# A hybrid decoder layer on eight cores: light weight blocks read as plain f32, a ring of 8 pieces, context through the ring

## The chip, the cores and the metric

One Trainium2 chip, all 8 cores, one launch. The time is that of the slowest core in microseconds of the device; the figures shown are medians of a few executions. No core talks to another: four groups of 64 tokens times two halves of the output columns make eight independent programs of one text.

## The reference, cut to what matters

256 tokens, D = 2048, everything float32.

```python
h = _rms(x, norm1_g); proj = h @ w_in
# proj is cut into conv_bg, conv_cg, conv_v, fq, fk, fv, f_logit, mq, gate_logit
y_conv = conv_bg * _causal_dwconv(conv_cg * conv_v, conv_w);  o_conv = y_conv @ w_conv_out
log_f = log_sigmoid(f_logit + b_f)
o_fox = _forgetting_attention(_rms(fq, fox_q_g), _rms(fk, fox_k_g), fv, log_f) @ w_fox_out
o_mem = _memory_attention(mq, mem, mem_norm_g, w_mem_kv, mem_q_g, mem_k_g) @ w_mem_out
g = sigmoid(gate_logit)
merged = g[:, :, 0] * o_conv + g[:, :, 1] * o_fox + g[:, :, 2] * o_mem
x = x + merged @ w_out
h2 = _rms(x, norm2_g)
x = x + square(relu(h2 @ w_up)) @ w_down
```

The causal convolution has three taps, so a core needs two tokens ahead of its own 64 for conv_cg and conv_v: the halo, 66 rows. Keys and values of both attentions need all 256 tokens (of x, or of mem).

## The kernel before, in words

**The stream.** A core reads all the weights it needs once, as N = 256 pieces of 1 MiB (`in_w`), each four k-slices of 128 x 512. `SLOTS` (L63 to L71) is the order of the pieces, and every engine's program is one loop over slots n with the same table. A block of 512 columns has four pieces (`proj` two, `down` sixteen). Kinds: `mk, mv, fk, fv` are HEAVY (keys and values of mem and x, all 256 tokens, two accumulator banks); `cc, cv` are the conv blocks with halo; `cb, mq, fq, gate, proj` are light blocks of the 64 own tokens; `wo, up, down` are the blocks at the end (`DIRECT`). `stream_order` lays a heavy piece among the others about every 3.7 slots; the last heavy piece is slot 121, `proj` ends at 143.

**SP** issues one DMA a piece into a ring of `RING` = 6 buffers `raw`; the DMA of piece n waits until PE has used piece n - 6 (L377, L384). It also loads the tokens of mem and x in eight quarters of 512 KiB into two buffers `ctx_raw` (L361 to L368), each after the quarter two before it is done (`ctx_ready`). The pieces of `FINE` (the first and the last six) come as four DMAs, and each quarter is waited for by itself.

**Splitting.** A piece ahead of `wo` is split for exact products: ACT copies each half to `whi` in fp32r (L415, 4 buffers), DVE subtracts it from `raw` to get `wlo` (L646), in slot n itself. PE waits for `lo_ready` (L969). The own tokens are split too: `own_parts` holds high and low part side by side, so one light k-slice is two matmuls with 128 weight columns (L1017, L1018), whose two rows a token are added when the block is turned (`fold`). A halo k-slice is three matmuls (L984 to L986), a heavy one six (L977 to L979). `DIRECT` blocks aren't split: L1013 multiplies `raw` as plain f32 with 64 weight columns, even k into the upper, odd k into the lower 64 rows of the bank; `fold2` adds them. The trace records such a product as two matmuls.

**What becomes of a block.** ACT evacuates the bank into one of three `stage` buffers with the scale of the norm (L458) at `EVAC_AT`, PE turns it (L1038, L1036, or L1034 for keys) at `TURN_AT`, ACT or DVE takes it at `TAKE_AT`. Evacuation stands three slots behind the block's last piece, taking three behind the turn. Keys are normed on the way (`key_...`), queries by `norm_sums`. The attention is six units (`UNIT_AT`): scores at slot s, DVE's maximum at s + 2, ACT's exponential at s + 4, turning at s + 6, values at s + 9, output at s + 12. `context_square`, `context_sums`, `context_hi` and `context_lo` norm and split the tokens of mem and x. PE adds up the context sums at `MEM_SUM` = slot 14 (L1054) and `X_SUM` = 64. `f_events` make the forget gates.

**What sets the order.** Each engine works its own queue in the order in which the loop writes it; a wait stops all that is behind it. The tables are computed from `SLOTS` by the rules at L121 to L179.

Of the kernel before, what the change touches and what calls it, by code (L numbers as in the profile page):

```python
# [22 lines left out]
P = 128  # L23
# [22 lines left out]
RING, HI_RING, STAGES = 6, 4, 3  # L46
# [5 lines left out]
FIRST_LIGHT = ([("cc", 0), ("cc", 1), ("cv", 0), ("cv", 1), ("cb", 0), ("cb", 1), ("mq", 0), ("mq", 1)]  # L52
# [24 lines left out]
N = len(SLOTS)  # L77
ORDER = sorted({what for what, _ in SLOTS}, key=lambda what: max(n for n in range(N) if SLOTS[n][0] == what))
# [6 lines left out]
FINE = [0] + list(range(N - 6, N))  # L85
DIRECT = ("wo", "up", "down")
WHOLE = [n for n in range(N) if SLOTS[n][0][0] in DIRECT]
SPLIT_FINE = [n for n in FINE if n not in WHOLE]


def halves_up_to(n, h):

    return HALVES * sum(m not in FINE and m not in WHOLE for m in range(n)) + h + 1


def uses(n, h=HALVES - 1):

    return HALVES * n + h + 1
# [5 lines left out]


# [10 lines left out]

QUARTERS = KT // PK  # L121
CTX_AT = [2, 5, 3 + RING + 1, 6 + RING + 1]
for q in range(QUARTERS):
    CTX_AT.append(max(SLOTS.index((("mv", 1), q)) + 3, CTX_AT[-2] + RING + 1))
OWN_SUM, MEM_SUM, X_SUM = 1, CTX_AT[QUARTERS - 1] + 1, CTX_AT[-1] + 1
F_SLOT = X_SUM + 8

NORM_AT, EVAC_AT, TURN_AT, TAKE_AT = [], [], [], []

TAKE_LATER = {("proj", 10): 2, ("proj", 11): 1}  # L130

EVAC_LATER = {("proj", 11): 2}
for g, (b, t) in enumerate(GROUPS):
    kind = ORDER[b][0]
    evac = END[b] + (1 if kind in DIRECT else EVAC_LATER.get(ORDER[b], 3))
    if kind in ("mk", "fk"):
        evac = max(evac, (MEM_SUM if kind == "mk" else X_SUM) + 5)
    if g >= STAGES:
        evac = max(evac, TURN_AT[g - STAGES] + 2)
    turn = max(evac + (5 if b in KEYS else 0), TAKE_AT[g - 2] if g >= 2 else 0, TURN_AT[-1] if g else 0)  # L140
    take = turn + (0 if kind in DIRECT else TAKE_LATER.get(ORDER[b], 3))
    if g in NORMS:
        take = max(take, NORM_AT[-1] + 8 if NORM_AT else 0, F_SLOT + 12 if kind == "fq" else 0)
        NORM_AT.append(take)
    EVAC_AT.append(evac)
    TURN_AT.append(turn)
    TAKE_AT.append(take)
E_WO, E_UP = END[AT["wo", 3]], END[AT["up", 0]]
EVACUATED_AT = [EVAC_AT[GR[bt]] if bt in GR else END[bt[0]] + 3 for bt in EVACS]
# [4 lines left out]
UNITS, UNIT_SLOTS, UNIT_STEP = 6, 12, 7  # L154
# [14 lines left out]
for u in range(UNITS):  # L169
    k, q, v, _ = unit_blocks(u)  # L170
    at = max(TAKE_AT[GR[k, 1]], NORM_AT[NORMS.index(GR[q, 0])] + 6, EVACUATED_AT[EV[v, 1]] - 9,
# [26 lines left out]
C_FOLD2 = C_FOLD + T  # L198
C_ALL = C_FOLD2 + T
# [9 lines left out]
def build(nc, t_in, out):  # L209
    ctx = ExitStack()  # L210
    with ctx:
# [53 lines left out]

        own_tmp = keys[:].rearrange("p k m -> p (k m)")[:, 0:KT * TH].rearrange("p (k m) -> p k m", k=KT)
# [6 lines left out]
        wf_parts = o_fox[:].rearrange("p c m -> p (c m)")[:, 0:2 * FH * KT + P]  # L273
# [17 lines left out]
        ident, fold, fold2 = col[:, C_ID:C_ID + P], col[:, C_FOLD:C_FOLD + T], col[:, C_FOLD2:C_FOLD2 + T]  # L291
# [23 lines left out]
        col_landed, late_landed, own_landed = sem("col_landed"), sem("late_landed"), sem("own_landed")  # L315
        ctx_landed = [sem(f"ctx_landed{i}") for i in range(2)]
# [3 lines left out]
        own_gained, own_hi, own_ready, own_squared = (sem("own_gained"), sem("own_hi"), sem("own_ready"),  # L320
# [943 lines left out]
```

## Time and profile before

| what | value |
|---|---|
| median of 3 executions | 862.45 us (860.3 to 863.32) |
| profiled execution | 861.18 us |
| its span on the slowest core (7) | 859.7 us; all cores 850.6 to 859.7 |
| PE busy | 727.3 us (85%), 3316 matmuls |
| DVE busy, ACT busy | 443.1 us (52%), 417.3 us (49%) |
| DMA | 274.63 MB, mean 319 GB/s |
| granted TensorE clock, mean of each core | 0.988 to 0.998 |

A busy engine is one with an instruction in it. PE's matmuls overlap (one of 0.39 us starts each 0.23 us), so for PE's pace one reads the starts in the order of time. Shares are means: here the program has a first part with all the side work, up to about 510 us, and a second part of plain products.

### The profile page before, as it was taken

Reading aid. Unit: us, or ns where it says so; the run is one execution under the profiler, and the core shown is the slowest. Engines: PE = TensorE matmul, PEld = TensorE weight load, DVE = VectorE, ACT = ScalarE, POOL = GpSimd, SP = SyncE. Lnnn points to the kernel's source line nnn. Section 1 sums busy time; section 2 is a strip of 40 time slices with the busy share of each in tenths; the row PEclk is TensorE's granted clock in tenths of the full one; section 3 lists DMA queues with packets and bytes.
Section 4 is the critical chain, followed back from the end, with each engine's and each line's share of the span. In section 5 each row is a group of like instructions: output and inputs, shape, how many; then the busy total and the mean of one; then the engine's idle time right before and its main releaser. Section 6 shows DMA issues by size and latency. Waiting matters only on the chain.

```text
span 859.7 us, 10606 instructions; the slowest of 8 cores (850.6 to 859.7 us)
## 1 busy us (share of the span) xinstructions
PE 727.3 (85%) x3316; PEld 461.9 (54%) x3316; DVE 443.1 (52%) x555; ACT 417.3 (49%) x563; POOL 0.2 (0%) x4
## 2 busy tenths in 40 slices
PE   4799998999799999999999898677767776776667
PEld 2467786887678888877787663222222222221222
DVE  4898779798979688897688871110000000000000
ACT  3866778869878598898779750010000000000000
POOL 0000000000000000000000000000000000000000
PEclk9899999999899999999999999999999999999999
DMA  8999999999878799989879999999999999999996
GB/s 248 325 315 298 345 334 342 332 299 309 276 283 280 272 322 334 330 313 334 290 292 310 337 347 347 333 341 350 345 327 342 346 343 328 343 343 351 325 334 216
DMA packets 41814, 274.63 MB, mean 319 GB/s; under 512 B 4640, under 2 KB 5024, under 8 KB 9888
## 3 DMA queue, kind: packets, MB, share of 16 engines
q1 hardware_dynamic: 41760, 273.95, 94.5%
q8 instruction: 29, 0.48, 0.2%
q14 instruction: 25, 0.20, 0.1%
HBM read 273.67 MB, written 0.26 MB: 319 GB/s over the span
## 4 chain that ended last, share of the span: by engine, by line
PE 49%; DMA 41%; DVE 4%; ACT 3%; issue 2%; SPq 1%; DVEq 0%; ACTq 0%
DMA raw<-in_w 41%; PE bank L1017 8%; PE bank L1018 7%; PE bank L977 6%; PE bank L978 6%; PE bank L979 6%; PE bank L1013 5%; DVE wlo L646 3%; PE bank L1038 2%; ACT whi L415 1%; PE bank L984 1%; PE bank L985 1%; PE bank L986 1%; PE bank L1124 1%; SPq L380 1%
## 5 line engine op out<-in xcount | busy, mean ns | idle before, releaser
L646 DVE TENSOR_TENSOR wlo<-raw,whi 128x1024 fp32r<-128x1024 f32 x286 | 334.3, 1219 | 52.7 <-ACT whi L415 50.2
L415 ACT ACTIVATE whi<-raw 128x1024 fp32r<-128x1024 f32 x286 | 285.3, 1056 | 65.4 <-DMA raw<-in_w 62.8
L1013 PE MATMUL bank<-raw,h 128*64 128x512 f32 x512 | 124.0, 602 | 56.0 <-DMA raw<-in_w 55.9
L1017 PE MATMUL bank<-whi,own_parts 128*128 128x512 f32 x288 | 117.2, 407 | 6.7 <-DVE wlo L646 6.7
L458 ACT ACTIVATE stage<-bank,sm 128x512 f32<-128x512 f32 (+1 forms) x46 | 31.7, 689 | 184.0 <-PE bank L1013 177.8
L1018 PE MATMUL bank<-wlo,own_parts 128*128 128x512 f32 x288 | 113.8, 395 | 0.0
L977 PE MATMUL bank<-whi,parts 128*128 128x512 f32 x256 | 102.8, 402 | 4.5 <-DVE wlo L646 4.3
L1013 PEld LDWEIGHTS bank<-raw,h 128*64 128x64 f32 x512 | 36.0, 136 | 130.7 <-issue 130.3
L978 PE MATMUL bank<-whi,parts 128*128 128x512 f32 x256 | 101.5, 397 | 0.0
L979 PE MATMUL bank<-wlo,parts 128*128 128x512 f32 x256 | 101.2, 395 | 0.0
L793 DVE TENSOR_SCALAR merge_tmp<-bank 128x256 f32<-128x256 f32 x16 | 6.8, 424 | 179.0 <-PE bank L1038 179.0
L1013 PE MATMUL bank<-raw,acts 128*64 128x512 f32 x256 | 68.3, 611 | 28.6 <-DMA raw<-in_w 28.6
L458 ACT ACTIVATE stage<-bank 128x512 f32<-128x512 f32 x18 | 10.5, 585 | 145.1 <-PE bank L1013 142.6
L1017 PEld LDWEIGHTS bank<-whi,own_parts 128*128 128x128 f32 x288 | 54.4, 189 | 23.8 <-issue 12.6
L1038 PEld LDWEIGHTS bank<-col,stage 128*128 128x128 f32 x416 | 52.9, 193 | 23.5 <-issue 21.3
L1018 PEld LDWEIGHTS bank<-wlo,own_parts 128*128 128x128 f32 x288 | 54.5, 189 | 10.9
L1013 PEld LDWEIGHTS bank<-raw,acts 128*64 128x64 f32 x256 | 19.6, 136 | 75.0 <-issue 74.9
L977 PEld LDWEIGHTS bank<-whi,parts 128*128 128x128 f32 x256 | 49.1, 192 | 16.8 <-issue 6.4
L1038 PE MATMUL bank<-col,stage 128*128 128x64 f32 x416 | 54.9, 276 | 1.0 <-ACT stage L458 1.0
L979 PEld LDWEIGHTS bank<-wlo,parts 128*128 128x128 f32 x256 | 49.1, 192 | 10.7
L978 PEld LDWEIGHTS bank<-whi,parts 128*128 128x128 f32 x256 | 49.0, 192 | 9.8
L797 DVE TENSOR_TENSOR out_sb<-bank,x 128x256 f32<-128x256 f32 x2 | 0.9, 426 | 93.5 <-PE bank L1038 93.5
(153 smaller groups left out, 561.3 us busy)
## 6 DMA issues: line engine op xcount, KB each, us to landing
raw<-in_w SPq DMA_DIRECT2D x249, 1024.0 KB, 12.4
raw<-in_w SPq DMA_DIRECT2D x28, 256.0 KB, 13.9
ctx_raw<-in_mem_t SPq DMA_DIRECT2D x4, 512.0 KB, 10.0
ctx_raw<-in_x_t SPq DMA_DIRECT2D x4, 512.0 KB, 8.6
own_raw<-in_own_t SPq DMA_DIRECT2D x1, 528.0 KB, 5.3
late<-in_late SPq DMA_DIRECT2D x1, 256.0 KB, 10.9
out<-out_sb SPq DMA_DIRECT2D x2, 128.0 KB, 5.5
col<-in_col SPq DMA_DIRECT2D x1, 235.0 KB, 2.7
```

The source lines that it names most:

```text
L380: sp.dma_start(raw[:, n % RING, s], w_stream[n][:, s]).then_inc(fine_landed[n][kk], 16)
L415: act.activation(whi[:, n % HI_RING, s], raw[:, n % RING, s], ACT.Copy).then_inc(hi_ready, 1)
L458: act.activation(dst, acc(b, t)[0:rows, :], ACT.Copy, scale=scale).then_inc(evacuated, 1)
L646: dve.tensor_tensor(lo[:, s], src[:, s], hi[:, s].bitcast(F32), ALU.subtract).then_inc(lo_ready, 1)
L977: pe.matmul(acc(b, t), ctx_parts[:, 1, k, s], hi[:, kk, :], start=first, stop=False)
L978: pe.matmul(acc(b, t), ctx_parts[:, 0, k, s], hi[:, kk, :], start=False, stop=False)
L979: ins = pe.matmul(acc(b, t), ctx_parts[:, 0, k, s], lo[:, kk, :], start=False, stop=last)
L984: pe.matmul(dst, own_parts[:, k, 1:2 * TH:2], hi[:, kk, :], start=first, stop=False)
L1013: ins = pe.matmul(acc(b, 0)[T * side:T * (side + 1), :], lhs, raw[:, n % RING, COLS * kk:COLS * (kk + 1)], start=k < 2, stop=k >= last_k - 1)
L1017: pe.matmul(acc(b, 0), lhs, hi[:, kk, :], start=first, stop=False)
L1018: ins = pe.matmul(acc(b, 0), lhs, lo[:, kk, :], start=False, stop=last)
L1038: ins = pe.matmul(turn_bank(g)[:, T * c:T * (c + 1)], src, fold2 if kind in DIRECT else fold, start=True, stop=True)
```

## The change

1. **Light blocks as plain f32.** `cb, mq, fq, gate, proj` are multiplied like the `DIRECT` blocks, by the same line, from `raw`, with `own_g` (the own tokens times the gain, not split), `y`, `o_mem` and `o_fox` as plain f32. Only `cc, cv` and HEAVY are split (`SPLIT`, 48 pieces where there were 144). The low parts of `y`, `o_mem` and `o_fox` are no longer made.
2. **Ring.** 8 buffers `raw` instead of 6, 3 `whi` instead of 4, counted over split pieces alone. The split of piece n + 3 (`LEAD`) stands in slot n.
3. **Context through the ring.** The tokens of mem and x are four pieces of the stream (`ctx`, slots 1, 4, 54, 63), N = 260. `ctx_raw` is gone. The DMA into a buffer that held context waits for `ctx_ready`.
4. **The tables.** Conv blocks come as cb, cc, cv; the first heavy piece is slot 5 in both, and the last is slot 124. Evacuation stands in the block's last slot, the turn and the taking one slot later; attention steps lie at s, s + 1, s + 2, s + 3, s + 4; `MEM_SUM` is slot 6, `X_SUM` 65. A key block is turned four slots behind its evacuation. Only the last two pieces (and the first) are `FINE`.

```diff
-RING, HI_RING, STAGES = 6, 4, 3
+RING, HI_RING, STAGES, LEAD = 8, 3, 3, 3
...
+    slots.insert(1, (("ctx", 0), 0))
+    slots.insert(4, (("ctx", 0), 1))
+    slots.insert(slots.index((("mv", 1), 1)) + 1, (("ctx", 1), 0))
+    slots.insert(slots.index((("mv", 1), 3)) + 1, (("ctx", 1), 1))
...
-FIRST_HEAVY, HEAVY_STEP, HEAVY_GAP = 5, 3.7, 1.5
+FIRST_HEAVY, HEAVY_STEP, HEAVY_GAP = 3, 3.75, 1.5
...
-FINE = [0] + list(range(N - 6, N))
+FINE = [0] + list(range(N - 2, N))
+SPLIT_KINDS = ("cc", "cv") + HEAVY
+SPLIT = [n for n in range(N) if SLOTS[n][0][0] in SPLIT_KINDS]
...
+OWN_SUM, MEM_SUM, X_SUM = 2, CTX_AT[QUARTERS - 1] + 1, CTX_AT[-1] + 1
...
+    turn = max(evac + (4 if b in KEYS else 1), TAKE_AT[g - 2] if g >= 2 else 0, TURN_AT[-1] if g else 0)
+    take = turn
...
+            def wait_for_room(n, h):
+                if n < RING:
+                    return
+                m = n - RING
+                if m in CTX:
+                    sp.wait_ge(ctx_ready, 2 * (CTX.index(m) + 1))
+                else:
+                    sp.wait_ge(used, uses(m, h))
...
             def split_hi(n):
-                if n in WHOLE:
-                    return
+                at = SPLIT.index(n)
+                act.wait_ge(landed[n % RING], 16 * landings(n))
                 for h in range(HALVES):
...
+                    if at >= HI_RING:
+                        act.wait_ge(used, uses(SPLIT[at - HI_RING], h))
...
             for n in range(LAST_SLOT + 1):
-                if n < N:
-                    split_hi(n)
+                if n + LEAD in SPLIT:
+                    split_hi(n + LEAD)
...
-                        lhs = own_parts[:, k, 2 * HALO:2 * TH]
-                    if kind in DIRECT:
-                        side = k % 2
-                        ins = pe.matmul(acc(b, 0)[T * side:T * (side + 1), :], lhs,
-                                        raw[:, n % RING, COLS * kk:COLS * (kk + 1)], start=k < 2, stop=k >= last_k - 1)
-                        used_up(kk, ins)
-                        continue
-                    pe.matmul(acc(b, 0), lhs, hi[:, kk, :], start=first, stop=False)
-                    ins = pe.matmul(acc(b, 0), lhs, lo[:, kk, :], start=False, stop=last)
+                        if b == 0 and k in (0, KT // 2):
+                            pe.wait_ge(own_ready, 1 + (k > 0))
+                        lhs = own_g[:, k, HALO:TH]
+                    side = k % 2
+                    ins = pe.matmul(acc(b, 0)[T * side:T * (side + 1), :], lhs,
+                                    raw[:, n % RING, COLS * kk:COLS * (kk + 1)], start=k < 2, stop=k >= last_k - 1)
```

PE at a light block that is turned, amid the gates, before. The names: `own_parts`, `whi` and `wlo` are the split forms, `stage` the evacuated block, `parts` the split context.

```order
L1017 MATMUL bank<-whi,own_parts 128x512 [waits lo_ready]
L1018 MATMUL bank<-wlo,own_parts 128x512
L1017 MATMUL bank<-whi,own_parts 128x512
L1018 MATMUL bank<-wlo,own_parts 128x512
L1038 MATMUL bank<-col,stage 128x64 [waits evacuated,act_took]
L1038 MATMUL bank<-col,stage 128x64 x3
L977 MATMUL bank<-whi,parts 128x512 [waits lo_ready,ctx_ready]
```

PE at such a place in the changed kernel (L981 is the plain f32 product, L1002 the turn, L942 the first heavy product):

```order
L1002 MATMUL bank<-col,stage 128x64 [waits evacuated,act_took]
L1002 MATMUL bank<-col,stage 128x64 x3
L981 MATMUL bank<-raw,own_g 64x512 [waits evacuated,landed3]
L981 MATMUL bank<-raw,own_g 64x512 x3
L981 MATMUL bank<-raw,own_g 64x512 [waits landed4]
L981 MATMUL bank<-raw,own_g 64x512 x3
L942 MATMUL bank<-whi,parts 128x512 [waits lo_ready,ctx_ready]
```

A light piece is four products instead of eight, and it waits for the landing alone.

DVE at the start, before: the first context quarter is summed among the splits of halo pieces, and no PE instruction needs the four sums until slot 14.

```order
L646 TENSOR_TENSOR wlo<-raw,whi 128x1024 [waits hi_ready]
L674 TENSOR_REDUCE ss_part<-ctx_sq 128x256 [waits ctx_squared]
L646 TENSOR_TENSOR wlo<-raw,whi 128x1024 [waits hi_ready] x2
L662 RECIPROCAL sm<-sm 128x2 [waits root_ready]
```

DVE at the start of the changed kernel, from the first split (piece 5) to the fourth sum, which PE needs in slot 6:

```order
L623 TENSOR_TENSOR wlo<-raw,whi 128x1024 [waits hi_ready] x2
L652 TENSOR_REDUCE ss_part<-ctx_sq 128x256 [waits ctx_squared]
...
L640 RECIPROCAL sm<-sm 128x2 [waits dve_step,root_ready]
...
L623 TENSOR_TENSOR wlo<-raw,whi 128x1024 [waits hi_ready] x2
L652 TENSOR_REDUCE ss_part<-ctx_sq 128x256 [waits ctx_squared]
L663 SCALAR_TENSOR_TENSOR parts<-raw,col,parts 128x256 [waits ctx_hi]
L663 SCALAR_TENSOR_TENSOR parts<-raw,col,parts 128x256 x3
L623 TENSOR_TENSOR wlo<-raw,whi 128x1024 [waits hi_ready] x2
L652 TENSOR_REDUCE ss_part<-ctx_sq 128x256 [waits ctx_squared]
```

The sums moved ahead of nearly all halo pieces, with three splits between them. SP's queue there, in the changed kernel; the two rows with `ctx_ready` are the pieces of slots 9 and 12:

```order
L380 DMA raw<-in_w 128x2048 x7
L380 DMA raw<-in_w 128x2048 [waits used]
L380 DMA raw<-in_w 128x2048 [waits ctx_ready]
L380 DMA raw<-in_w 128x2048 [waits used] x2
L380 DMA raw<-in_w 128x2048 [waits ctx_ready]
```

Before, only the small context loads had that wait at this place, behind pieces that were issued. Now weight pieces have it.

## Rows read from the trace of the kernel before

**Rows 1.** The page: the span, and busy us, share, instructions.

```profile
span 859.7 us, 10606 instructions; the slowest of 8 cores (850.6 to 859.7 us)
PE 727.3 (85%) x3316; PEld 461.9 (54%) x3316; DVE 443.1 (52%) x555; ACT 417.3 (49%) x563; POOL 0.2 (0%) x4
```

**Rows 2.** Stretches: us, busy us of each engine, PE clock, DMA share, GB/s.

```profile
0.00:56.00 56.00, 37.31 (x140) 24.10 (x141) 39.20 (x52) 35.57 (x48) 0.20 (x4) 0.94 0.95 292
56.00:220.00 164.00, 160.09 (x746) 124.62 (x745) 137.47 (x162) 128.25 (x174) 0.00 (x0) 1.00 0.99 322
220.00:240.00 20.00, 15.32 (x52) 11.82 (x51) 19.48 (x28) 15.11 (x21) 0.00 (x0) 0.74 0.74 273
240.00:447.50 207.50, 207.50 (x995) 167.16 (x994) 168.44 (x196) 172.40 (x236) 0.00 (x0) 1.00 0.88 305
447.50:510.00 62.50, 57.71 (x294) 44.79 (x293) 53.03 (x60) 49.24 (x62) 0.00 (x0) 1.00 0.98 330
510.00:840.00 330.00, 235.15 (x1054) 85.19 (x1054) 25.11 (x61) 16.10 (x24) 0.00 (x0) 0.99 1.00 339
840.00:860.00 20.00, 14.20 (x45) 4.22 (x42) 0.42 (x1) 0.60 (x1) 0.00 (x0) 1.00 0.60 209
```

**Rows 3.** Waits of PE, 56 to 447.5 us: total, times, longest.

```profile
PE bank L1017 <- DVE wlo L646: 6.7, 4, 2.6
PE bank L977 <- DVE wlo L646: 1.7, 1, 1.7
```

**Rows 4.** PE in order of time: start us, us; a heavy piece, light pieces, a turn.

```profile
254.22 0.48 PE L977 MATMUL bank<-whi,parts 128*128 128x512 f32 x1
...
259.80 0.40 PE L1017 MATMUL bank<-whi,own_parts 128*128 128x512 f32 x1
260.03 0.39 PE L1018 MATMUL bank<-wlo,own_parts 128*128 128x512 f32 x1
...
261.62 1.00 PE L1038 MATMUL bank<-col,stage 128*128 128x64 f32 x8
262.44 0.47 PE L1017 MATMUL bank<-whi,own_parts 128*128 128x512 f32 x1
```

**Rows 5.** PE in order of time: first products of slots 9 and 10.

```profile
56.02 0.40 PE L984 MATMUL bank<-whi,own_parts 128*66 128x512 f32 x1
...
58.81 0.39 PE L984 MATMUL bank<-whi,own_parts 128*66 128x512 f32 x1
```

**Rows 6.** PE in order of time: plain f32 pieces and turns of `wo`.

```profile
511.06 1.94 PE L1013 MATMUL bank<-raw,merged 128*64 128x512 f32 x8
512.93 1.10 PE L1038 MATMUL bank<-col,stage 128*128 128x64 f32 x8
513.96 1.94 PE L1013 MATMUL bank<-raw,merged 128*64 128x512 f32 x8
...
516.87 3.65 PE L1013 MATMUL bank<-raw,merged 128*64 128x512 f32 x16
```

**Rows 7.** ACT in order of time at the start: splits of pieces 2 and 5.

```profile
20.98 2.00 ACT L415 ACTIVATE whi<-raw 128x1024 fp32r<-128x1024 f32 x2 [4.48 <-DMA raw<-in_w]
...
31.26 2.01 ACT L415 ACTIVATE whi<-raw 128x1024 fp32r<-128x1024 f32 x2 [1.84 <-DMA raw<-in_w]
```

**Rows 8.** Groups by shape, ACT and DVE: busy us, mean ns, idle before.

```profile
L415 ACT ACTIVATE whi<-raw 128x1024 fp32r<-128x1024 f32 x286 | 285.3, 1056 | 65.4 <-DMA raw<-in_w 62.8 <-PE bank L979 1.8 <-PE bank L1018 0.5
...
L646 DVE TENSOR_TENSOR wlo<-raw,whi 128x1024 fp32r<-128x1024 f32 x286 | 334.3, 1219 | 52.7 <-ACT whi L415 50.2 <-DVE norm_sq L658 0.7 <-DVE merged L780 0.5
L674 DVE TENSOR_REDUCE ss_part<-ctx_sq 128x256 f32<-128x1024 f32 x8 | 16.0, 2001 | 0.0
L683 DVE SCALAR_TENSOR_TENSOR parts<-ctx_raw,col,parts 128x256 fp32r<-128x256 f32 x32 | 13.3, 477 | 0.0
```

**Rows 9.** PE in order of time: the last products and the last turn.

```profile
844.58 10.29 PE L1013 MATMUL bank<-raw,acts 128*64 128x512 f32 x30 [1.37 <-DMA raw<-in_w]
855.86 1.08 PE L1038 MATMUL bank<-col,stage 128*128 128x64 f32 x8 [1.00 <-ACT stage L458]
```

More of the change, by code:

```diff
@@ L82, with splits_up_to @@
 END = [SLOTS.index((what, pieces(what[0]) - 1)) for what in ORDER]
-FINE = [0] + list(range(N - 6, N))
[L86 to L93, printed above, removed]
+FINE = [0] + list(range(N - 2, N))
+SPLIT_KINDS = ("cc", "cv") + HEAVY
+SPLIT = [n for n in range(N) if SLOTS[n][0][0] in SPLIT_KINDS]
+def splits_up_to(n, h):
+    return HALVES * SPLIT.index(n) + h + 1
 def uses(n, h=HALVES - 1):
-    return HALVES * n + h + 1
+    return HALVES * (n - sum(c < n for c in CTX)) + h + 1
 def landings(n):
@@ L121 @@
 QUARTERS = KT // PK
[L122 to L133, printed above, removed]
-    kind = ORDER[b][0]
[L135 to L141, printed above, removed]
+CTX_AT = [CTX[j // 2] + j % 2 for j in range(2 * QUARTERS)]
@@ new lines @@
+OWN_SUM, MEM_SUM, X_SUM = 2, CTX_AT[QUARTERS - 1] + 1, CTX_AT[-1] + 1
+F_SLOT = X_SUM + 4
+NORM_AT, EVACUATED_AT, TURN_AT, TAKE_AT = [], [], [], []
+for b, t in EVACS:
+    kind = ORDER[b][0]
+    evac = max(END[b], OWN_SUM + 2)
+    if kind in HEAVY:
+        evac = max(evac, (MEM_SUM if kind[0] == "m" else X_SUM) + 2)
+    if (b, t) in GR and GR[b, t] >= STAGES:
+        evac = max(evac, TURN_AT[GR[b, t] - STAGES] + 1)
+    if EVACUATED_AT:
+        evac = max(evac, EVACUATED_AT[-1])
+    EVACUATED_AT.append(evac)
+    if (b, t) not in GR:
+        continue
+    g = GR[b, t]
+    turn = max(evac + (4 if b in KEYS else 1), TAKE_AT[g - 2] if g >= 2 else 0, TURN_AT[-1] if g else 0)
+    take = turn
@@ L142 @@
     if g in NORMS:
-        take = max(take, NORM_AT[-1] + 8 if NORM_AT else 0, F_SLOT + 12 if kind == "fq" else 0)
+        take = max(take, NORM_AT[-1] + 5 if NORM_AT else 0, F_SLOT + 12 if kind == "fq" else 0)
         NORM_AT.append(take)
-    EVAC_AT.append(evac)
     TURN_AT.append(turn)
     TAKE_AT.append(take)
-E_WO, E_UP = END[AT["wo", 3]], END[AT["up", 0]]
-EVACUATED_AT = [EVAC_AT[GR[bt]] if bt in GR else END[bt[0]] + 3 for bt in EVACS]
+E_WO = END[AT["wo", 3]]
+EVAC_AT = [EVACUATED_AT[EV[bt]] for bt in GROUPS]
@@ L982, in products @@
                     if kind in ("cc", "cv"):
+                        if kind == "cc" and c == 0 and k == 0:
+                            pe.wait_ge(own_split, 2)
                         dst = acc(b, 0)[0:TH, :]
@@ L1044, in squares_of_own @@
                 for i in range(2):
-                    ins = pe.matmul(norm_bank[:, 2 * i:2 * i + 2], ss_part[:, i, 0:P], ones[:, 0:2], start=True,
+                    ins = pe.matmul(norm_bank[:, 2 * i:2 * i + 2], ss_own[:, i], ones[:, 0:2], start=True,
                                     stop=True)
@@ L1157, in _ @@
             pe.wait_ge(col_landed, 16)
-            pe.wait_ge(own_ready, 2)
             for n in range(LAST_SLOT + 1):
-                if n < N:
+                if n < N and n not in CTX:
                     products(n)
@@ L1174, in _ @@
                         turn(g)
+                for i, at in enumerate(NORM_AT):
+                    if n == at + 1:
+                        norm_sums(i)
                 if n == E_WO + 2:
```

314 lines of the change are left out of this document (136 added, 178 removed).

## The prediction

> **What bounds the kernel now.** I read four views in this order: the totals, the stretches with DMA share and rate, PE's waits, and PE's instructions in order of time. The totals [rows 1] show PE 85% busy, but that is a mean over two different halves. The stretches [rows 2] part them. From 510 to 840 us the DMA share is 1.00 at 339 GB/s, and PE is busy 235 of 330 us: the weight stream alone sets the pace, one piece of 1,048,576 bytes every 3.09 us. From 240 to 447.5 us PE is busy 207.5 of 207.5 us, and the DMA share falls to 0.88 (305 GB/s): here PE sets the pace, and a full ring holds the stream back. From 56 to 220 us both are nearly full. DVE and ACT are busy 78 to 84% in these stretches, yet all waits of PE for a piece to be split, from 56 to 447.5 us, come to 8.4 us [rows 3]. So 95 splits fewer free two engines that hardly hold anybody up. What counts is PE's time up to the last heavy piece (it ends at 447.5), how many bytes are in by then, and the rest of the stream at 339 GB/s.
>
> **PE's price of each kind of piece** (start to start, at the full clock). Heavy: 254.22 to 259.80 is 5.58 us, with a slow first step; 24 matmuls at 0.227 are 5.45 [rows 4]. A halo piece (cc, cv): 56.02 to 58.81, 2.79 us [rows 5]. A light piece as it is: 259.80 to 261.62, 1.82, and 1.86 with its usual step of 0.232 [rows 4]. A plain f32 piece is not shown in this part of the program, but the later blocks run by the same line with the same shapes [rows 6]: eight records take 1.94 us and sixteen 3.65, so a further piece in a row adds 1.71; from a piece to a turn after it are 1.87 (511.06 to 512.93), and from that turn to the next piece 1.03 (512.93 to 513.96), where a turn before took 0.82 (261.62 to 262.44) [rows 4]. So the f32 piece costs 1.71 to 1.76 in a row, and each change to other work some 0.2 more. Between slot 9 and the last heavy piece the changed order has 69 light pieces in 39 such rows, with 17 turns of light blocks: 69 x 1.76 + 39 x 0.2 + 17 x 0.1 = 131 us, or 1.90 each. Bounds: 69 x 1.71 = 118, and 69 x 2.0 = 138. **The f32 reading therefore saves PE nothing; my value is 0.04 us a piece above the split form.**
>
> The f32 product is two records of 0.43 us, and two products, on the upper and the lower half of the output rows, run side by side. The Trainium skill (FP8 and Floating Point Precision, TensorE Precision Notes) says that true FP32 takes four passes through the array. That speaks against the change: four products of 512 columns with four passes at 2.4 GHz would be 3.41 us, an estimate from that page, against 1.86 for the split. By that rule without pairing the sum would be 107 us higher; the rows above show the pairing.
>
> **The start.** Before, slot 9 of the stream starts on PE at 56.02 [rows 5]. The pieces until then are 7 halo pieces and 2 heavy ones, 30 us of work; now they are 4 light, 1 halo and 2 heavy ones, 21 us. The stream limits this part: piece 5 is split from 31.26 on, right after ACT waited for it [rows 7], with about as many bytes ahead of it as now, so the first heavy product can run from 33 to 39. Then PE meets a new wait: at slot 6 (it was slot 14) it needs all four context sums. DVE's order has these behind one another after ACT's first half of piece 5 (32.3 us): three pieces split in both halves at 2.4 us, three sums at 2.0, two context remainders at 4 x 0.48 = 1.9, and 1.5 for the small chain of the own scale [rows 8]: 7.2 + 6.0 + 3.8 + 1.5 = 18.5, so 50.8; as parts of the first split overlap ACT I take 49. PE waits 39 to 49. What is queued behind: slots 7 and 8, the first turn, and on SP the piece of slot 12, which waits for the same context (ctx_ready), so the stream pauses too. After it PE does 1.7 (sums), 2.8, 0.8 and 5.5: slot 9 starts at **60**, bounds 56 (the pieces land earlier than I think) and 64.
>
> **From slot 9 to the last heavy piece.** Before: 447.5 - 56.0 = 391.5 us. Of this 30 heavy pieces are 163.5, 9 halo pieces 25.1, 74 light ones 137.6; 65.3 remain. Of these, 8.4 are waits for splits [rows 3], and 5.2 the clock, which shows 0.74 from 220 to 240 [rows 2], so part of that stretch ran at 1.2 GHz. That leaves 51.7 for turns, attention and norms. Now: 163.5 + 15 x 2.79 = 41.9 + 131 + 50.0 (one pair of context sums lies before slot 9 now) = 386.4. The waits for splits should go, since a split begins three slots ahead, and a slot is 1.8 us at least, against 1.06 + 2 x 1.22 for a split [rows 8]. New waits take their place, as turns, attention steps and evacuations now follow within one slot instead of three to six: ACT evacuates a block at its last slot and PE turns it one slot later, with 1.8 us between them for a 0.7 us evacuation. I take 4 us for them and the clock together; bounds 0 and 25. The last heavy piece then ends at 60 + 386.4 + 4 = **450** against 447.5.
>
> **The rest of the stream.** Before, from 447.5 on, 62.5 us at 330, 330 at 339 and 20 at 209 GB/s are 20.6 + 111.9 + 4.2 = 136.7 MB [rows 2]. When the last heavy piece ends, 134 pieces follow it before and 135 now. The ring lets 8 instead of 6 be in flight or landed, so 137.7 + 1.05 - 2.10 = 135.7 MB remain by pieces, 1 MB less than before, which is 3.1 us; held against the count of issues (127 then, 132 now) it is the same. Hidden: the freed ACT and DVE time. The context bytes (4.2 MB) are the same in either form, now as 4 pieces of the ring. The tail: PE ends about 3 us behind the stream now, since the last six pieces wait for each quarter by itself: 30 records in 10.29 us are 0.69 us a product [rows 9]. With two such pieces it is 1 to 2 us behind: 2 us gained. SP has 16 fine issues fewer there: 1 us.
>
> **Sum:** 859.7 + 2.5 (last heavy piece later) - 3.1 (ring) - 3 (tail) = 856.1 us of span. I give the better rate of the stretch from 447.5 to 510 (330, where 339 was possible, 1.7 us) half its worth, 0.8: 855.3. The profiled execution took 861.18 with a span of 859.7; the median shown is 862.45. So 855.3 + 1.5 = 856.8 beside that run and **858.0** beside the median. A measurement of this kernel tells 0.3%, 2.6 us, from no change.
>
> **Rivals.** (A) *The sum holds:* 851 to 864, chance 0.50; of it 0.27 lies below 859.9 and 0.23 within 0.3%. (B) *PE's stretch shortens:* the f32 pieces follow one another at 1.71 with nothing lost at the changes (-13 us), the first context wait is short (-4), no new waits (-4). For it: DVE and ACT each lose 190 of 286 half splits, 232 and 201 us of work [rows 8], so everything they owe PE comes at once. Against it: the rows of turns beside f32 pieces. With about two thirds of this: 844 to 848, chance 0.18. (C) *The tight order costs more than the slack it replaces (slower):* place: PE's turn one slot behind the block's last product. ACT does its queue in order: ahead of the evacuation at slot n stands the split of piece n + 3, which waits for that piece's landing; behind it the taking of the turned block, PE's attention steps and DVE's. Where the stream is less than three pieces ahead, PE waits for a landing at each turn. 29 turns, each some 0.8 us late, are 23 us: 873 to 882. It decides from 0.2 us a turn on, since that eats the gain of 5 us. For it: from 56 to 220 the DMA share is 0.99 [rows 2], so there is little lead there. Against it: the ring holds two pieces more. Chance 0.30. (D) *The products don't pair up,* as when each waits for its own quarter [rows 9]: 4 x 0.69 = 2.74 us a piece, 0.84 more on 69 pieces, 58 us: 915. Chance 0.02. By the skill's four passes (the same section) it would be the 107 us above, some 965; nothing in the rows bears that out.
>
> Chances: faster by over 0.3% 0.27 + 0.18 = 0.45; within 0.23; slower 0.32. The range holds A, most of B, and the near part of C: 845 to 875. A's own range, its bounds of start, clock and waits combined, is 850 to 866.
>
> **What would show it.** Right: the last heavy product ends near 450; a wait of PE near 10 us before the first context sums (L1017 of the changed file); f32 pieces of light blocks with 1.7 to 1.9 us between starts; DMA share 1.00 and 339 GB/s from there; ACT and DVE under 60% busy before that. Wrong: PE idle spread over many turns (C), or the last heavy piece well before 440 (B); a stream rate after it other than 339 would break the last term, and a clock of 0.5 after the early wait would add up to half of the time that it lasts.

## The result, and the profile after

| | before | changed |
|---|---|---|
| median | 862.18 us (4 executions, 860.3 to 863.32) | 881.5 and 880.17 us; ratio 1.022 [1.0185, 1.0253] |
| first product of slot 9 on PE | 56.7 us (core 2) | 62.4 us (core 2) |
| last product of the last heavy piece | 443.3 us | 468.9 us |
| end of the span | 859.1 us | 879.8 us |
| predicted | | 858.0 (845 to 875), faster 0.45, slower 0.32 |

The forecast was wrong in sign and outside its range: 23 us slower than forecast, 19 us slower than before. In four of six executions of the changed kernel, and in none of the four of the kernel before beside it, some or all of the cores showed a granted clock of 0.81 for long stretches and took 890 to 915 us; the table and the ratio leave these executions out, and below "even" cores are those that ran without it (mean clock 0.96 or more), here core 2 of the profiled execution.

Stretches of the changed kernel on core 2, columns as in [rows 2] (us, busy us of PE, PEld, DVE, ACT and POOL, PE clock, DMA share, GB/s):

```profile
0.00:60.00 60.00, 32.52 (x110) 19.19 (x111) 32.69 (x53) 25.14 (x40) 0.20 (x4) 0.80 0.83 261
60.00:220.00 160.00, 156.24 (x721) 100.61 (x720) 82.59 (x105) 84.46 (x121) 0.00 (x0) 0.99 0.93 303
220.00:240.00 20.00, 20.00 (x94) 10.70 (x93) 7.79 (x11) 7.10 (x12) 0.00 (x0) 1.00 0.97 300
240.00:450.00 210.00, 198.84 (x924) 118.91 (x925) 63.93 (x98) 86.32 (x144) 0.00 (x0) 0.96 0.91 300
450.00:510.00 60.00, 60.00 (x300) 30.11 (x298) 11.33 (x22) 16.67 (x29) 0.00 (x0) 1.00 0.95 315
510.00:840.00 330.00, 235.82 (x1072) 86.70 (x1068) 26.25 (x63) 17.86 (x27) 0.00 (x0) 0.99 1.00 339
840.00:880.00 40.00, 24.82 (x104) 8.24 (x104) 0.42 (x1) 0.60 (x1) 0.00 (x0) 0.97 0.78 264
sum 880.00, PE 728.24 PEld 374.46 DVE 225.00 ACT 238.14 POOL 0.20; mean PE 104.03 PEld 53.49 DVE 32.14 ACT 34.02 POOL 0.03
```

From 510 us on it is the same kernel as [rows 2]: 339 GB/s. The loss lies ahead of that. DVE and ACT are busy 225 and 238 us where they were 443 and 417 [rows 1], as the change meant, yet PE waits more. At 240 to 450 us it is busy 198.8 of 210 us, where it was 207.5 of 207.5 [rows 2], its clock is 0.96 instead of 1.00, and the stream takes in 300 instead of 305 GB/s. All its waits from 60 to 470 us (total, times, longest):

```profile
PE bank L1087 <- ACT prob_t L551: 4.1, 2, 2.5
PE bank L1039 <- ACT norm_sq L479: 4.0, 1, 4.0
PE bank L998 <- ACT stage L501: 2.4, 1, 2.4
PE bank L1000 <- ACT keys L457: 2.1, 2, 1.1
PE bank L1002 <- ACT stage L444: 1.3, 1, 1.3
PE bank L1002 <- ACT keys L457: 1.0, 1, 1.0
```

No wait for a split is left (they were 8.4 us, [rows 3]). In their place stand 14.9 us in eight waits, all for ACT, all at steps that now stand one slot behind what they need, or less: values of the attention (L1087), sums of a query norm (L1039), turns of keys (L998), of conv blocks (L1000) and of light blocks (L1002). The longest of them, in PE's order of time, and what stands behind it:

```profile
308.05 1.00 PE L1002 MATMUL bank<-col,stage 128*128 128x64 f32 x8
308.98 5.37 PE L981 MATMUL bank<-raw,own_g 128*64 128x512 f32 x24
318.34 1.19 PE L1039 MATMUL bank<-norm_sq,ones 128*128 128x256 f32 x2 [3.99 <-ACT norm_sq L479]
318.97 0.99 PE L942 MATMUL bank<-whi,parts 128*128 128x512 f32 x1
319.76 0.63 PE L943 MATMUL bank<-whi,parts 128*128 128x512 f32 x1
320.19 0.63 PE L944 MATMUL bank<-wlo,parts 128*128 128x512 f32 x1
```

What ACT did in that time, in its order:

```profile
310.25 0.70 ACT L444 ACTIVATE stage<-bank,sm 128x512 f32<-128x512 f32 x1
310.82 2.02 ACT L400 ACTIVATE whi<-raw 128x1024 fp32r<-128x1024 f32 x2
315.84 1.28 ACT L490 ACT_TABLE_LOAD   x1 [3.00 <-DVE sm L702]
317.14 0.21 ACT L490 ACTIVATE sm<-sm 128x8 f32<-128x8 f32 x1
317.25 0.37 ACT L479 ACTIVATE norm_sq<-bank 128x256 f32<-128x256 f32 x1
```

The squares that PE needs (L479) take 0.37 us. They are taken in slot 81 of the loop, and ahead of them in ACT's queue stands a step of the same slot, the root of a key block's norm (L490): it waits 3.0 us for DVE, which itself first finishes a split, and then loads its table for 1.28 us. Nearly all the time that PE waits, ACT's queue is idle or loading.

The heavy products behind the wait start 0.43 us apart, at the full clock 0.227 [rows 4]: the clock had fallen to 0.5, 1.2 GHz. Each longer wait has such a stretch behind it. The four up to 470 us (the clock is the last number but two):

```profile
201.90:205.30 3.40, 3.40 (x9) 0.69 (x6) 0.61 (x2) 0.30 (x1) 0.00 (x0) 0.50 0.91 320
249.60:256.40 6.80, 6.80 (x25) 4.02 (x26) 5.83 (x8) 5.68 (x12) 0.00 (x0) 0.50 0.88 322
317.90:321.30 3.40, 2.96 (x7) 2.42 (x8) 0.95 (x5) 2.34 (x8) 0.00 (x0) 0.50 0.96 318
375.90:382.70 6.80, 5.87 (x17) 2.94 (x18) 2.07 (x2) 4.37 (x12) 0.00 (x0) 0.50 0.72 264
```

PE was busy 19.0 us in them, so they cost up to 9.5 us. These waits were of 1.6, 2.5, 4.0 and 2.4 us; behind the four others, of 1.3 us or less, no such stretch stands. The start, the f32 pieces, the last heavy product and the tail, in PE's order of time:

```profile
38.73 1.94 PE L981 MATMUL bank<-raw,own_g 128*64 128x512 f32 x8
48.13 3.55 PE L1017 MATMUL bank<-ones,ss_part 128*128 128x2 f32 x16 [7.46 <-DVE ss_part L652]
...
62.36 0.40 PE L951 MATMUL bank<-whi,own_parts 128*66 128x512 f32 x1
...
352.11 3.65 PE L981 MATMUL bank<-raw,own_g 128*64 128x512 f32 x16
355.70 0.50 PE L942 MATMUL bank<-whi,parts 128*128 128x512 f32 x1
...
468.94 0.39 PE L944 MATMUL bank<-wlo,parts 128*128 128x512 f32 x1
...
868.56 6.31 PE L981 MATMUL bank<-raw,acts 128*64 128x512 f32 x24 [1.39 <-DMA raw<-in_w]
875.87 1.08 PE L1002 MATMUL bank<-col,stage 128*128 128x64 f32 x8 [1.00 <-ACT stage L444]
```

PE waits for the context sums until 48.13 us (forecast 49), slot 9 starts at 62.36 (forecast 60), and two f32 pieces up to the next piece take 3.59 us, 1.79 each (forecast 1.71 to 1.76, and 0.2 per change). The last heavy product starts at 468.94, where 450 was forecast.

### The profile page after: what moved, and what is told of

Same layout as the page of the kernel before. It is cut to its first block, busy times and chain, and to the rows that moved or that the text cites. A ratio compares the mean times of both kernels' runs of the same rounds, so it can differ in the third digit from the quotient of the medians.

```text
span 914.5 us, 9455 instructions; the slowest of 8 cores (873.5 to 914.5 us)
## 1 busy us (share of the span) xinstructions
PE 770.1 (84%) x3316; PEld 398.5 (44%) x3316; DVE 225.1 (25%) x351; ACT 238.2 (26%) x371; POOL 0.2 (0%) x4
## 4 chain that ended last, share of the span: by engine, by line
PE 55%; DMA 38%; ACT 3%; issue 2%; DVE 1%; SPq 0%; ACTq 0%; DVEq 0%
DMA raw<-in_w 38%; PE bank L981 22%; PE bank L942 7%; PE bank L943 7%; PE bank L944 7%; PE bank L1002 3%; PE bank L951 2%; PE bank L952 2%; PE bank L953 2%; PE bank L1087 1%; PE bank L1017 1%; ACT whi L400 1%; ACT keys L457 1%; DVE wlo L623 1%; PE bank L1100 1%
## 5 line engine op out<-in xcount | busy, mean ns | idle before, releaser
L981 PE MATMUL bank<-raw,h 128*64 128x512 f32 x512 | 124.0, 602 | 58.3 <-DMA raw<-in_w 58.1
L981 PE MATMUL bank<-raw,own_g 128*64 128x512 f32 x576 | 159.3, 694 | 15.1 <-DMA raw<-in_w 15.1
L623 DVE TENSOR_TENSOR wlo<-raw,whi 128x1024 fp32r<-128x1024 f32 x96 | 114.8, 1223 | 174.4 <-ACT whi L400 173.7
L942 PE MATMUL bank<-whi,parts 128*128 128x512 f32 x256 | 112.1, 438 | 4.4 <-DVE wlo L623 4.4
L400 ACT ACTIVATE whi<-raw 128x1024 fp32r<-128x1024 f32 x96 | 98.0, 1059 | 54.2 <-DMA raw<-in_w 23.2
L943 PE MATMUL bank<-whi,parts 128*128 128x512 f32 x256 | 108.9, 425 | 0.0
L944 PE MATMUL bank<-wlo,parts 128*128 128x512 f32 x256 | 108.6, 424 | 0.0
L981 PEld LDWEIGHTS bank<-raw,h 128*64 128x64 f32 x512 | 36.6, 136 | 132.8 <-issue 132.7
L981 PE MATMUL bank<-raw,acts 128*64 128x512 f32 x256 | 63.3, 601 | 32.8 <-DMA raw<-in_w 32.8
L981 PEld LDWEIGHTS bank<-raw,own_g 128*64 128x64 f32 x576 | 43.6, 153 | 95.5 <-issue 93.5
L1002 PEld LDWEIGHTS bank<-col,stage 128*128 128x128 f32 x416 | 53.0, 198 | 39.4 <-issue 38.7
L942 PEld LDWEIGHTS bank<-whi,parts 128*128 128x128 f32 x256 | 54.2, 212 | 32.6 <-issue 22.1
L1002 PE MATMUL bank<-col,stage 128*128 128x64 f32 x416 | 58.6, 286 | 2.4 <-ACT stage L444 1.5
L944 PEld LDWEIGHTS bank<-wlo,parts 128*128 128x128 f32 x256 | 54.3, 212 | 11.4
L943 PEld LDWEIGHTS bank<-whi,parts 128*128 128x128 f32 x256 | 54.5, 213 | 10.0
L981 PEld LDWEIGHTS bank<-raw,acts 128*64 128x64 f32 x256 | 18.8, 136 | 75.8 <-issue 75.7
L981 PE MATMUL bank<-raw,merged 128*64 128x512 f32 x128 | 31.0, 602 | 14.3 <-DMA raw<-in_w 14.3
L951 PE MATMUL bank<-whi,own_parts 128*66 128x512 f32 x64 | 28.4, 444 | 0.0
L952 PE MATMUL bank<-whi,own_parts 128*66 128x512 f32 x64 | 28.1, 439 | 0.0
```

Of the source, the lines that this page charges most:

```text
L400: act.activation(whi[:, at % HI_RING, s], raw[:, n % RING, s], ACT.Copy).then_inc(hi_ready, 1)
L623: dve.tensor_tensor(wlo[:, n % RING, s], raw[:, n % RING, s], whi[:, at % HI_RING, s].bitcast(F32), ALU.subtract).then_inc(lo_ready, 1)
L942: pe.matmul(acc(b, t), ctx_parts[:, 1, k, s], hi[:, kk, :], start=first, stop=False)
L943: pe.matmul(acc(b, t), ctx_parts[:, 0, k, s], hi[:, kk, :], start=False, stop=False)
L944: ins = pe.matmul(acc(b, t), ctx_parts[:, 0, k, s], lo[:, kk, :], start=False, stop=last)
L951: pe.matmul(dst, own_parts[:, k, 1:2 * TH:2], hi[:, kk, :], start=first, stop=False)
```

## The experiments

**The light blocks alone.** The kernel before, and in it only the f32 reading; its ring of 6, its context buffers, its table of slots and its distances stay.

```diff
+PLAIN = DIRECT + ("cb", "mq", "fq", "gate", "proj")
-WHOLE = [n for n in range(N) if SLOTS[n][0][0] in DIRECT]
+WHOLE = [n for n in range(N) if SLOTS[n][0][0] in PLAIN]
...
-                        lhs = own_parts[:, k, 2 * HALO:2 * TH]
-                    if kind in DIRECT:
+                        lhs = own_g[:, k, HALO:TH]
+                    if kind in PLAIN:
```

I ran it twice, the second time on another chip and beside the spread-out version below.

> The kernel before with one part of the change alone: the light blocks (cb, mq, fq, gate, proj) are multiplied as plain f32 and are not split; ring of 6, context buffers, all tables as before. Theory T (the tight order costs the time, the f32 pieces are neutral): PE's price of a light piece is 1.7 to 1.95 us against 1.86, the 8 us of waits for splits shrink, so 855 to 866 us beside 862. Rival L (the f32 pieces themselves cost it): 875 to 885, with the last heavy piece ending 15 to 20 us after 447.

> The kernel before with the light blocks as plain f32 and nothing else, the same kernel as e1_light_alone, now beside the spread-out version of the changed kernel on one chip. Theory 1 (the f32 reading is the part of the change that gains, by freeing DVE and ACT at the start and at each split; ring, context and tables give nothing more once they are spread out): 0.988 to 0.993 of the kernel before, and within 0.3% of e10_all_apart_again. Rival (ring and context through the ring gain some 4 us of their own once nothing waits): e10 is 3 to 8 us faster than this one.

Measured: 0.9906 [0.9877, 0.9936] the first time, 0.989 [0.9875, 0.9906] the second (851.78 against 861.08 us). So the reading itself gains about 1%, more than theory T allowed, although a light piece costs PE about as much. Stretches, core 1 of the second run:

```profile
0.00:450.00 450.00, 430.00 (x2022) 260.98 (x2024) 192.37 (x281) 213.03 (x337) 0.20 (x4) 1.00 0.97 318
450.00:510.00 60.00, 52.39 (x270) 23.40 (x268) 7.98 (x19) 6.56 (x12) 0.00 (x0) 1.00 1.00 342
```

and all its waits of PE from 56 to 450 us:

```profile
PE bank L969 <- DVE parts L685: 0.9, 1, 0.9
```

The waits for splits are gone from this part and nothing stands in their place: the old distances give ACT three to six slots. The clock is 1.00 up to 450 us, where the kernel before had 0.74 from 220 to 240 [rows 2]. The last heavy product starts at 431.85 us on this core.

**The three short distances, each by itself.** The context sums (`MEM_SUM`) at slot 11 instead of 6; in the attention units PE's transposes at s + 4 and its values at s + 6; the blocks and norms one slot later.

```diff
-OWN_SUM, MEM_SUM, X_SUM = 2, CTX_AT[QUARTERS - 1] + 1, CTX_AT[-1] + 1
+OWN_SUM, MEM_SUM, X_SUM = 2, CTX_AT[QUARTERS - 1] + 6, CTX_AT[-1] + 1
```

> The changed kernel with PE's context sums of mem at slot 11 instead of 6. Theory T: the first context wait (7 to 8 us on PE before L1017) goes, and the chain at the start moves up: slot 9 starts some 6 us earlier, total 6 to 8 us less than 880, with the last heavy piece as much earlier. Rival S (the stream limits the start, since the piece of slot 12 waits for the context anyway): the wait moves to a landing, total within 2 us of 880.

```diff
-UNITS, UNIT_SLOTS, UNIT_STEP = 6, 5, 4
+UNITS, UNIT_SLOTS, UNIT_STEP = 6, 7, 4
...
-                    if n == s + 4:
+                    if n == s + 6:
                         pe.wait_ge(prob_taken, u + 1)
```

> The changed kernel with the attention steps further apart: PE turns the weights at s + 4 instead of s + 3, multiplies the values at s + 6 instead of s + 4, ACT follows. Theory T: the waits of PE for prob_t (4.1 us, the longest 2.5) and the drops to the lower clock after them go: 5 to 9 us less than 880. Rival L (the light pieces cost it, waits are a detail): within 3 us of 880.

```diff
+    slack = int(kind not in ("proj", "wo", "up", "down"))
-    evac = max(END[b], OWN_SUM + 2)
+    evac = max(END[b] + slack, OWN_SUM + 2)
...
-    turn = max(evac + (4 if b in KEYS else 1), TAKE_AT[g - 2] if g >= 2 else 0, TURN_AT[-1] if g else 0)
-    take = turn
+    turn = max(evac + (5 if b in KEYS else 1), TAKE_AT[g - 2] if g >= 2 else 0, TURN_AT[-1] if g else 0)
+    take = turn + slack
...
-                    if n == at + 1:
+                    if n == at + 2:
                         norm_sums(i)
```

> The changed kernel with slack of one slot more for every block ahead of proj: evacuation one slot after the last piece, turn one later (five for keys), taking one after the turn, norm steps one later each. Theory T: the waits of PE for ACT at turns and norms (some 11 us in all) and the clock drop behind the norm wait go: 8 to 14 us less than 880. Rival L: within 3 us of 880.

Measured on even cores: sums later 869 and 875 us (two cores in all), units apart 873 to 881 us in five executions, blocks and norms apart 857 and 858 us (two cores), against 873 to 880 us of the changed kernel. The first two gave less than I had expected (some 5 us instead of 6 to 8, nothing instead of 5 to 9), the third takes away 20 us, where I had expected 8 to 14. The units kernel starts slot 62 at 235.3 us, 2 us ahead of the changed kernel on the same core 5 (237.4), and its next heavy piece at 263.5 us, 3 us behind it (260.8). PE, core 5 of the units kernel, in between:

```profile
243.54 2.32 PE L981 MATMUL bank<-raw,own_g 128*64 128x512 f32 x10
250.85 3.33 PE L1017 MATMUL bank<-ones,ss_part 128*128 128x2 f32 x15 [4.99 <-DVE ss_part L652]
```

It now comes early to the sums of x's context and waits 5 us, and from 250 to 258 us its clock is 0.50. With blocks and norms apart (core 5, from 222 us on, where its clock is 1.00):

```profile
222.00:450.00 228.00, 228.00 (x1101) 136.87 (x1098) 82.77 (x126) 106.97 (x174) 0.00 (x0) 1.00 0.97 320
```

PE is busy throughout, the clock is 1.00, the stream has 320 GB/s where the changed kernel had 300.

**Norms and blocks parted, all three together, and a ring of 6.** These four ran on another chip, on which the kernel before took 868.4 us in its one execution at an even clock; so I compare times between the same slots as well. Two of them part the third distance: the steps of the query norms alone, and the blocks alone.

> The changed kernel with one more slot in the steps of the query norms alone (sums, root, scale); turns and evacuations stay tight. Theory 1 (each wait is paid once, with the clock that falls after it): the wait of 4.4 us before the norm sums at 311 us goes, and the half clock of 3.4 to 6.8 us behind it, so 6 to 8 us less than the changed kernel on cores of the same clock: 868 to 871 against 873 to 880. Rival (the turns hold the rest up anyway, a later wait grows by what this one gives): 873 to 880 as before.

> The changed kernel with one more slot for evacuation, turn and taking of the blocks (five for keys) alone; the norms stay tight. Theory 1 (each wait is paid once): the waits at the turns (2.8, 1.9, 1.3 and two of 0.7 above a normal step) go, the two before the values of the attention (2.2, 2.7) too, since units shift, and the half clock behind them: 12 to 15 us less, 861 to 866 us on cores with a clock of 0.97 or more; with e6_norms_apart's gain it adds up to the 20 us that e4_turns_apart gave. Rival (the norms are where it binds): under 5 us less, 870 to 876.

Their edits are the parts of the last diff: the norm steps (its last lines) alone, and `slack` and the keys alone. Norms apart: even cores 872 to 884 us, where I had expected 868 to 871, no clear gain. From the first product of slot 62 to that of slot 124, core 1 takes 217.9 us (240.2 to 458.2), the changed kernel 223.8 (239.8 to 463.6): the 6 us come. But ahead of that all four even cores have a wait that was not there before, and on two of them (0 and 5) the clock fell behind it, while it stayed at 1.00 on cores 1 and 4 (core 5, wait and stretch):

```profile
PE bank L1076 <- ACT prob L544: 2.8, 1, 2.8
```

```profile
200.00:214.00 14.00, 12.16 (x39) 8.26 (x40) 7.03 (x12) 6.63 (x10) 0.00 (x0) 0.53 0.72 229
```

Blocks apart: 866.3 us in the execution with even cores, the profiled one (cores 858.9 to 864.7), and 205.1 us from slot 62 to 124, 18.7 less than the changed kernel. All waits of PE from 60 to 470 us and the stretch, core 2:

```profile
PE bank L1001 <- ACT keys L458: 2.9, 1, 2.9
PE bank L1077 <- ACT prob L545: 0.5, 1, 0.5
```

```profile
60.00:450.00 390.00, 387.10 (x1831) 237.91 (x1831) 159.45 (x222) 185.88 (x287) 0.00 (x0) 1.00 0.97 318
```

The norm's wait vanishes too, though the norms stay tight. ACT's order shows why (core 2; L480 are the squares that PE needs, L491 is the root of the key block's norm):

```profile
303.36 0.38 ACT L480 ACTIVATE norm_sq<-bank 128x256 f32<-128x256 f32 x1 [0.32 <-PE bank L1003]
304.14 1.28 ACT L491 ACT_TABLE_LOAD   x1
```

The extra slot moves the key's root from slot 81 to 82, while this query block is still taken in slot 81, which another rule of the tables fixes. So the squares now stand ahead of the root and its table load, not behind them. One slot in a block's chain is worth 18 to 20 us. I had expected 12 to 15 us here and that the two parts add up to the 20; the blocks have it all.

> The changed kernel with all three distances given back: context sums at slot 11 instead of 6, attention units with two slots between transposes and values, and one more slot for evacuations, turns and norms. Theory 1 (the distances are what the change lost): cores whose mean granted clock is 0.97 or more take 850 to 856 us, that is e4_turns_apart (857 to 858 on such cores) less the 1 to 5 us that the late sums give, since units alone gave nothing. Rival (later sums only move the pause: SP's piece for slot 12 waits for the same context and then comes 5 slots later, so the stream stands longer): such cores stay at 857 to 862. A core that runs at the 0.81 level from 58 to 220 us takes some 21 us more under either.

> The changed kernel with sums, units, turns and norms spread out, as e5_all_apart. Theory 1: 0.988 to 0.993 of the kernel before on cores of a clock of 0.98 and more, the same as e9_light_again. Rival (ring and context gain of their own): 0.983 to 0.988.

Measured: 860.3 and 862.3 us beside 868.4 the first time (even cores 848 to 863 us, on the slower chip), and on the third chip 855.8 us, 0.9942 [0.993, 0.9955]. With the late sums slot 9 starts at 52 us instead of 62, and the whole is some 5 us faster than with the blocks apart. With all distances back the changed kernel beats the one before, yet it is 4 us slower than the f32 reading alone; I had forecast the two equal, with the rival that ring and context bring more, so both fell. Most of what remains is the start: on the third chip the eight cores take in 264 to 289 GB/s up to 60 us, with the f32 reading alone 293 to 311, a difference of some 20 GB/s or 1.2 MB, which at 339 GB/s is 3.5 us. The same on core 6 of the first run (the kernel before has 292 GB/s up to 56 us, [rows 2]):

```profile
0.00:60.00 60.00, 36.72 (x140) 21.47 (x141) 35.89 (x51) 28.64 (x42) 0.20 (x4) 0.91 0.85 259
60.00:450.00 390.00, 382.13 (x1804) 234.19 (x1804) 154.93 (x222) 181.42 (x284) 0.00 (x0) 0.99 0.95 320
```

I put this down to the context in the ring: its buffers are held until the context is normed, and weight pieces wait for them. No run takes the context out of the ring again, so that stays argued; a smaller ring tells how much hangs on it there.

```diff
-RING, HI_RING, STAGES, LEAD = 8, 3, 3, 3
+RING, HI_RING, STAGES, LEAD = 6, 3, 3, 3
```

> The changed kernel with a ring of 6 raw buffers instead of 8, nothing else. The prediction's term: two pieces less in flight or landed when the last heavy piece ends are 2.1 MB, at 339 GB/s some 3 to 6 us more, so 878 to 885 us on cores with a clock of 0.97 or more, against 873 to 880. Rival 1 (the ring's share is nothing, the stream is caught up by then): 873 to 880. Rival 2 (the ring carries the pauses of SP for the context as well): over 885.

Measured: 905.3 and 906.2 us at best, cores of 892 to 908 us at a clock of 0.96 and 0.97: some 25 us more than the changed kernel, of which the slower chip has 6. Rival 2 holds. Core 6, up to 60 us:

```profile
0.00:60.00 60.00, 27.70 (x87) 15.75 (x88) 29.88 (x47) 23.80 (x37) 0.20 (x4) 0.80 0.71 222
```

Slot 7 now waits for the first context buffer and is issued at 36.0 us. By 60 us 13.3 MB are in, against 15.7 MB in the changed kernel and 17.6 MB before (56 us at 292 and 4 at 322 GB/s). The 2.4 MB are 7 us of the stream at 339 GB/s; where the rest of the 19 us comes from stays open.

**Does a wait by itself bring the clock down?** The kernel with the blocks apart, and three pauses put in by hand, in which PE waits for POOL:

```diff
+PAUSES = (71, 1), (89, 3), (105, 7)
...
+            for n, count in PAUSES:
+                pool.wait_ge(used, uses(n - 1))
+                for _ in range(count):
+                    if done:
+                        pool.wait_ge(paused, done)
+                    pool.memset(scratch[:], 0.0).then_inc(paused, 1)
+                    done += 1
...
+                for i, (at, _) in enumerate(PAUSES):
+                    if n == at:
+                        pe.wait_ge(paused, sum(count for _, count in PAUSES[:i + 1]))
```

> e7_blocks_apart's kernel, whose PE waits for nothing from 113 to 463 us, with three pauses put in by hand: before slots 71, 89 and 105 PE waits for one, three and seven clears of an unused buffer on POOL, one after the other. Nothing else waits for them. Theory 1 (a wait of PE of a few us by itself lets the clock fall to one half, and so costs about its own length again): no drop after the pause of about 1 us; 3.4 to 6.8 us of half clock shortly after the ones of about 2.5 and 5 us, each of which costs another 1.7 to 3.4 us; the last heavy piece comes later than in e7_blocks_apart by the pauses' sum plus 3 to 7 us. Rival (the drops come from what the waits stand beside, such as the small transposes and the norm products, not from the pause): three pauses, no drop, and the last heavy piece later by the sum of the pauses alone.

Measured: the first pause was over while PE still did products of the forget gates, and stopped nobody. The other two, PE on core 6, and the stretch that begins within the longer one:

```profile
326.97 3.62 PE L996 MATMUL bank<-raw,own_g 128*64 128x512 f32 x15 [2.26 <-POOL scratch L917]
...
380.46 3.68 PE L996 MATMUL bank<-raw,own_g 128*64 128x512 f32 x8 [4.83 <-POOL scratch L917]
384.07 0.78 PE L957 MATMUL bank<-whi,parts 128*128 128x512 f32 x1
```

```profile
378.00:384.70 6.70, 4.24 (x10) 1.39 (x11) 4.63 (x7) 0.35 (x1) 1.85 (x4) 0.50 0.70 242
```

One f32 piece takes 3.61 us here, 1.71 to 1.76 at the full clock. The longer pause brought a stretch of 3.4 or 6.8 us at 0.5 on each of the four even cores, the shorter one on two of them (4 and 7), and none on cores 5 and 6. From the first product of slot 62 to that of slot 124 core 6 takes 214.6 us (234.8 to 449.4), blocks apart 205.1: 9.5 more for 7.4 us of pauses (2.4 and 5.0 above a usual step). On top of the pauses that is 2 us on cores 5 and 6, where the clock fell once, and 3.0 and 3.4 us on cores 4 and 7, where it fell twice. So theory 1 holds for the longer pause and half of the time for the shorter one, the rival falls, and the price is at the low end of the 3 to 7 us that I had said, or below it.

**The tail.** The spread-out version, with the last six pieces in four DMAs each, as in the kernel before.

```diff
-FINE = [0] + list(range(N - 2, N))
+FINE = [0] + list(range(N - 6, N))
```

> e10_all_apart_again's kernel with the last six pieces in four DMAs each, as in the kernel before, instead of the last two. The prediction took 3 us of gain from coarser pieces (2 for PE closer behind the stream, 1 for fewer issues). If so: 2 to 4 us slower than e10_all_apart_again, and from SP's last issue to the end of the span longer by that. Rival (the last two fine pieces decide the end alone, the others never mattered): within 1 us.

Measured: 0.9989 [0.9968, 1.001] against 0.9942: 4 us slower by the ratios, 2.8 by the medians of the executions at an even clock (858.6 and 855.8). The forecast's 3 us for the tail were about right in size; these times don't part its two reasons, 2 us for PE and 1 for SP.

## Why the prediction was wrong, by its own steps

- **The start: right.** 48.1 us for the wait (49), 62.4 for slot 9 (60). It missed 2.4 us: the clock was at 0.5 from 44.8 to 55.0 us, within and behind the wait, which at 6.9 busy us costs up to 3.4; the text named that as a danger and priced it at nothing.
- **The price of an f32 piece, and the work from slot 9 to the last heavy piece: right.** The sum said 386.4 us without waits. Blocks apart, where hardly anything waits, takes 385.3 (63.0 to 448.3 us), 3.4 of them waits, so the work is 381.9, 4.5 less than the sum. Rival D (no pairing) fell.
- **"I take 4 us for them and the clock together": this step failed.** From slot 9 to the last heavy product it was 406.6 us (62.36 to 468.94), not 390.4. The rows account for it: 381.9 of work, 14.9 of waits and 9.5 of clock are 406.3, so 24 us stand where the text put 4. The bounds of 0 and 25 held it; the value was taken near the wrong end. The sentence behind it compared 1.8 us between last product and turn with 0.7 us of evacuation, and left out that ACT first finishes what is ahead of it. That is rival C, the mechanism that took place, with its chance of 0.30. It forecast 29 turns late by 0.8 us each, 23 us, 873 to 882 in all; measured were eight waits of up to 4 us, four of them paid again in part by the clock, and 880 us. It did not name the norms and the attention units, which took more than half of the waits, and it blamed the landing of the piece to be split, where ACT's rows at the longest wait show the norm of a key block and its table load ahead of a small step. The queue that I had called free was free of work, not of waits.
- **The rest of the stream: partly right.** From the last heavy product to the end it forecast 405.3 us, 6.9 less than before; it was 410.9. But the kernel before, on the same core 2, has 415.8 (443.3 to 859.1), so 5 of the 6.9 us came. The ring's term held: 135 MB remained (329 GB/s from 468.9 to 880 us) where the text said 135.7, and 137 before; its line "137.7 + 1.05 - 2.10" should start from its own 136.7. The tail brought 2.8 to 4. The better rate failed. From the last heavy product to 510 us, before and changed, both core 2:

```profile
443.30:510.00 66.70, 61.19 (x311) 46.30 (x310) 55.31 (x63) 50.83 (x64) 0.00 (x0) 1.00 0.99 334
468.90:510.00 41.10, 41.10 (x216) 18.41 (x217) 6.60 (x15) 10.28 (x19) 0.00 (x0) 1.00 0.93 307
```

  PE was still busy all the time, and the stream had 307 GB/s, not 339 and not the 334 of the kernel before.
- **"f32 reading saves PE nothing": right for the price, wrong as a verdict on the change's core.** That edit alone gains 9 us: the waits for splits and the clock that fell with them were 8.4 + 5.2 us in the text's own sum. They were written off against new waits that belong to another part of the change. I priced the parts as one bundle, so this gain and that loss never stood by themselves.
- Rival B (844 to 848) fell; it needed the gain without the tight order. A, likeliest, is what remains if the distances are given back (0.9942, 857 us beside 862), though that kernel has late sums and a slot more than the one that was forecast, so it doesn't bear out the sum.

The Trainium skill (TensorE: Matmul & The Clock Gate, HAM oscillation — how this bites in real kernels) describes the same in a kernel that waits for DMA: a wait in the middle of the matmuls takes PE back to the throttled clock, and the work behind it starts cold, each time anew. The longer pauses put in by hand agree on all four even cores (3.61 us for a piece of 1.71 to 1.76 right after the wait of 4.83 us), the shorter ones on two of them.

## What to carry to other kernels

Where an engine that must not stop takes what a slower chain hands it, count the slots of slack of each link, not the mean load of the chain: halving the load of DVE and ACT left waits of PE because they follow within one slot. Look also at what stands ahead of a short step in its engine's queue: here a key's root and its table load, put ahead of the squares by nothing but the tie of two slot numbers. Price a wait on TensorE at its length plus what the clock takes behind it (here 2 us for one of about 5), and look at what is early after a wait is removed, for it may wait at the next link. A change of several parts is priced part by part, since here one part gained 1% and another lost more than twice as much.

## What the runs showed of the hardware that was not expected

- A pause of PE of 2.3 us brought the clock down to 0.5 for 3.4 us on two of four cores and left it at 1.00 on the other two.
- The granted clock has a level of 0.81 as well, from about 58 to 220 us and longer, and it costs more than all that was measured above: in one execution of the changed kernel core 0 took 914.5 us and core 2 of the same die 879.8. The Trainium skill (TensorE: Matmul & The Clock Gate, Seeing it yourself) has such a level, 13/16 of the full clock, put on a whole die by a limit on peak current once three of its cores run dense matmuls. 13/16 is 0.8125; but here cores 0 and 1 had 0.81 from 58 to 220 us while cores 2 and 3 of their die had 0.99, so in this trace it did not hold the whole die. What brings it on stays open.
